# Order of VectorE's work between two recurrence heads and in a group's first pair of output tiles, and the place where the transfers of the down weights are issued

## The chip, the cores and the metric

The kernel runs on one core of one Trainium2 chip. TensorE multiplies matrices (its weight loads overlap its products), VectorE and ScalarE work element by element, GpSimd does the same for one step of the weights, and the DMA engines bring the weights from HBM. The metric is device microseconds of one execution, of which the median of several is taken. The execution whose trace is read here is a single one, so its own time stands beside the median.

## The reference

Two transformer blocks follow one another on 512 tokens of width 1024. The second block is built of two layers and works on 528 tokens (16 learned ones stand in front). Its layers are what the change touches: a gated linear recurrence with four heads, and a feed-forward of width 4096 with a squared ReLU.

```python
def chunk_step(S, inp):                      # hgrn2, one chunk, all heads
    q_c, k_c, v_c, lf_c = inp
    b = jnp.cumsum(lf_c, axis=2)
    o_inter = jnp.einsum('bhtk,bhkv->bhtv', q_c * jnp.exp(b), S)
    ...
    A = jnp.einsum('bhtk,bhtsk,bhsk->bhts', q_c, decay, k_c)
    o_intra = jnp.einsum('bhts,bhsv->bhtv', A, v_c)
    S_new = jnp.exp(b_last[:, :, 0, :])[..., None] * S + jnp.einsum(
        'bhsk,bhsv->bhkv', k_c * jnp.exp(b_last - b), v_c)
    return S_new, o_inter + o_intra
...
for l in range(DEPTH_2):
    ...
    x = x + mix @ w_out[l]
    h2 = rms_norm(x, norm2_g[l])
    x = x + jnp.square(jax.nn.relu(h2 @ w_ff1[l])) @ w_ff2[l]
```

## The kernel before

The program is written engine by engine, and the order of the instructions on each engine is the order in which they stand in the code; semaphores alone tie the engines together. No scheduler moves anything. Every float32 product is made of three products of a rounded lead and a rest: for a chunk of weights (128 x 1024) ScalarE writes the lead (`wh`, L1259), GpSimd subtracts it from the chunk and so writes the rest (`wl`, L604), and TensorE then multiplies lead by lead, lead by rest and rest by lead (L691 to L693).

**The recurrence heads.** Each layer goes through four heads in `recur`. For a head TensorE works off five levels of pair products, 3 to 7 (`pair_products`, L962 and L972; a level waits for `level_ready`, which VectorE's `level_operands` gives at L2448), then transposes keys (L1051, L1053), updates the state (L1058), forms the outputs (L1068, L1070; waits for `state_ready`), sums their squares (L1075) and spreads the inverse norms over the partitions (L1082; waits for `inv_ready`). Between these steps it works on other projections in slices called tiles, 32 of them for a head, so that it does not stand still while VectorE prepares the next step: `fill(FILL_LEVEL)` is 3 tiles ahead of each level, then 3, 2, 4, 4, 3 and 1. On VectorE `fill` takes the results of those tiles that end a unit: `values` at the 24th tile and `output_gates` at the 32nd, and, in the fourth head, a product into `acc` (L2609) at every fourth tile, which also frees a PSUM bank.

VectorE prepares the next head inside the present one: `prepare_keys` (a memset, L2544, and L2547), `prepare_decays` (L2551, L2553 and two levels of `level_up`), `base_inverses` (L2436 and L2437, reciprocals), `level_operands(BASE, h + 1)` (four products, L1931), and `level_up(BASE)` (two). What it does for the present head there is the state (L2641, L2644), `invert` (L1998), the scaling by the spread norms (L2666, L2667, then `v_ready`) and `zc`. Three pieces of that stretch are wanted much later: `rest_of_output(h - 1)` (`zcl`), in head 0 four operations on the convolution branch (L2638, `za`), and in heads 1 and 2 two rests of it (`zal`).

**The feed-forward by halves.** For three of four groups of hidden tiles the down projection is made as a two by two scheme with seven products instead of eight: `pair_of_tiles` makes two output tiles by STEPS = 7 steps of twelve products each (L914 to L916), four such pairs (p = 0 to 3) to a group, so 24 pairs in two layers, six of them first pairs. VectorE adds each step's result to `H` (L2145; `d_taken`), and TensorE may begin steps 2, 4 and 6 only after steps 0, 2 and 4 have been taken, since they sum onto the same bank or reuse it. In the first pair the taking of step 0 stands apart, in `beside` (L2167), called by `parts_of_pair`, because VectorE is then still making the operands of the group. Meanwhile VectorE sums the weights of the next pair: `first_sums` (L2072, L2073), `rest_of_first_sum` (L2079), `second_sum` (L2085), `third_sum` (L2091). ScalarE makes the leads of the next pair step by step (`lead_of_step`, L1345, each after `d_done` of the same step), GpSimd the rests (L618), and ScalarE's queue also issues the two transfers for the pair after the next (`fetch_pair`, L1327), which land in `dstage`; `copy_for_first_sums` (L1335) is the first that waits for them.

Of the kernel before, what the change touches and what calls it, by code (L numbers as in the profile page):

```python
# [154 lines left out]
def program(nc, xT, pT, metaT, w, w_down, w_mla, vec1, vec2, table, onehot, addmask, sink, rotary, folding, causal, pairs, out):  # L155
    ctx = ExitStack()
    with ctx:
# [1087 lines left out]
        def _(act):  # L1245
# [121 lines left out]
            def feed_forward_by_halves(tok, layer, summed=None):  # L1367

                for g in range(FF_GROUPS - 1):
# [10 lines left out]
                    for pair in range(first, first + PAIRS):  # L1380
                        for step in range(STEPS):
                            act.wait_ge(d_done, step_count(pair, step))
                            if pair + 1 < FF_PAIRS * (layer + 1):
                                lead_of_step(pair + 1, step)
                            if step == 2 and pair + 2 < FF_PAIRS * (layer + 1):
                                fetch_pair(pair + 2)
# [531 lines left out]
        def _(dve):  # L1918
# [183 lines left out]
            def parts_of_pair(k, tok, beside):  # L2102
# [17 lines left out]
                dve.drain().then_inc(sum_raw, 1)  # L2120
                dve.scalar_tensor_tensor(raw[3], raw[1], -1.0, tok.half(x1, 0), ALU.mult, ALU.subtract)
                dve.drain().then_inc(sum_raw, 1)
                if k == PAIRS - 1:
                    beside(2 * k)
# [7 lines left out]
            def pair_of_tiles(dst, pair, p, tok, following):  # L2132
# [3 lines left out]
                for step in range(STEPS):  # L2136
# [9 lines left out]
                    if following and step == 0:  # L2146
                        first_sums(pair + 1)
                    if following and step == 1:
                        rest_of_first_sum(pair + 1)
                    if following and step == 2:  # L2150
# [321 lines left out]
            for layer in range(LAYERS):  # L2472
# [142 lines left out]
                def recur(h):  # L2615
# [15 lines left out]
                    if h > 0:  # L2631
                        rest_of_output(h - 1)
                    if following:
                        prepare_keys(h + 1)
                    if h == 0:
                        dve.wait_ge(lnsig_ready, n.next(lnsig_ready))
                        for t in range(CONV_TILES):
                            dve.scalar_tensor_tensor(za[:, t, :], za[:, t, :], col2("ln_b", t), zsq[t], ALU.add, ALU.mult).then_inc(za_whole, 1)  # L2638
# [8 lines left out]
                    fill(FILL_KEYS + FILL_UPDATE + FILL_OUTPUT)  # L2647
                    fill(FILL_SUMS)
                    if following:
                        prepare_decays()  # L2650
                    invert(T2)
# [5 lines left out]
                    if 1 <= h < 3:  # L2657
                        for t in (2 * h - 2, 2 * h - 1):
                            dve.wait_ge(za_lead, n.next(za_lead))
                            less(zal[:, t, :], za[:, t, :], zah[:, t, :].bitcast(F32)).then_inc(za_ready, 1)  # L2660
                    if following:
                        base_inverses()
# [9 lines left out]
                    if following:  # L2672
                        level_operands(BASE, h + 1)
# [3 lines left out]
                    else:  # L2677
                        dve.drain()
                    fill(FILL_LAST)
# [362 lines left out]
```

## Time and profile before

| what | value |
|---|---|
| median of 3 runs | 2777.66 us (2774.75 to 2782.16) |
| the profiled execution | 2783.37 us, span 2781.6 us |
| TensorE busy | 2647.5 us, 95% of the span |
| VectorE, ScalarE, GpSimd busy | 1578.2, 1085.4, 983.5 us |
| mean granted TensorE clock | 0.973 |
| DMA | 215.27 MB, 77 GB/s over the span |

The span runs from the first to the last instruction; the profiled execution took 1.8 us more than that. TensorE is busy for almost all of it, so the places that matter are those few where it stands still, and the engine named as the one that ended its wait. Half of full clock is 1.2 GHz, full clock 2.4 GHz; the profile tells the granted clock of each stretch as a share of the full one.

### The profile page before, as it was taken

What the parts mean: (1) busy time and instruction counts of PE and PEld (TensorE: products, weight loads), DVE (VectorE), ACT (ScalarE), POOL (GpSimd) and SP (SyncE); (2) the same over time, 40 slices, a digit from 0 to 9 for tenths busy, and PEclk for the clock granted to TensorE, in tenths of its full rate; (3) what the DMA queues carried; (4) which work ended last, traced back from release to release, by engine and by line L of the source; (5) the groups of instructions that cost most, each with busy time, mean ns of one, the idle gap of its engine ahead of it and who ended that gap; (6) DMA issues with size and microseconds to landing.
All of it is one profiled execution on the core that took longest, in us unless ns stands there. A gap on an engine that the chain in (4) does not pass through costs nothing.

```text
span 2781.6 us, 43947 instructions
## 1 busy us (share of the span) xinstructions
PE 2647.5 (95%) x16728; PEld 2340.0 (84%) x16728; DVE 1578.2 (57%) x2426; ACT 1085.4 (39%) x1800; POOL 983.5 (35%) x492
## 2 busy tenths in 40 slices
PE   7998999999899998999999999999989999999998
PEld 5787678888699998888999999989977777788887
DVE  5665523224489885544375663599883353566642
ACT  4445423323442433443345543323324342454532
POOL 2111344444324221112456544443221113564554
PEclk9998999999999999999999999999999899999999
DMA  5220232323222121101322321222111112332223
GB/s 151 64 85 24 68 108 91 98 90 98 68 75 92 54 61 50 45 24 46 122 92 92 107 84 62 90 91 77 54 54 48 31 39 76 121 99 91 91 69 114
DMA packets 61757, 215.27 MB, mean 77 GB/s; under 512 B 8144, under 2 KB 8144, under 8 KB 61584
## 3 DMA queue, kind: packets, MB, share of 16 engines
q1 hardware_dynamic: 49280, 173.63, 19.8%
q10 hardware_dynamic: 11936, 37.99, 4.1%
q8 instruction: 123, 2.02, 0.3%
q0 software_dynamic: 368, 1.23, 0.1%
q14 instruction: 50, 0.41, 0.0%
HBM read 210.65 MB, written 2.16 MB: 77 GB/s over the span
## 4 chain that ended last, share of the span: by engine, by line
PE 38%; issue 26%; POOLq 13%; DVE 11%; DVEq 6%; POOL 2%; ACT 2%; DMA 1%; ACTq 0%
POOLq L605 13%; PE ps L691 9%; PE ps L692 8%; PE ps L693 8%; DVE ps L2529 3%; DVEq L2518 3%; PE ps L1121 2%; PE ps L674 2%; POOL dl L618 2%; DMA dstage<-w_down 1%; PE ps L1096 1%; PE ps L914 1%; PE ps L915 1%; PE ps L916 1%; PE ps L972 1%
## 5 line engine op out<-in xcount | busy, mean ns | idle before, releaser
L604 POOL TENSOR_TENSOR wl<-stage,wh 128x1024 fp32r<-128x1024 f32 x326 | 791.3, 2427 | 1698.6 <-ACT wh L1259 1696.7
L691 PE MATMUL ps<-Uh,wh 128*128 128x264 f32 (+1 forms) x2640 | 894.3, 339 | 29.4 <-DVE Ul L1937 11.7
L692 PE MATMUL ps<-Ul,wh 128*128 128x264 f32 (+1 forms) x2640 | 865.3, 328 | 0.0
L693 PE MATMUL ps<-Uh,wl 128*128 128x264 f32 (+1 forms) x2640 | 862.9, 327 | 0.0
L1259 ACT ACTIVATE wh<-stage 128x1024 fp32r<-128x1024 f32 x326 | 345.4, 1059 | 1047.2 <-PE ps L693 1040.2
L691 PEld LDWEIGHTS ps<-Uh,wh 128*128 128x128 f32 x2640 | 503.5, 191 | 91.3 <-POOL wl L604 12.9
L693 PEld LDWEIGHTS ps<-Uh,wl 128*128 128x128 f32 x2640 | 502.2, 190 | 42.7
L692 PEld LDWEIGHTS ps<-Ul,wh 128*128 128x128 f32 x2640 | 503.9, 191 | 40.1 <-issue 2.4
L2529 DVE SCALAR_TENSOR_TENSOR ps<-arena,v,ps 128x528 f32<-128x528 f32 x232 | 167.9, 769 | 8.3
L692 PE MATMUL ps<-HIDl,wh 128*128 128x512 f32 (+1 forms) x448 | 162.8, 363 | 0.0
L693 PE MATMUL ps<-HIDh,wl 128*128 128x512 f32 (+1 forms) x448 | 162.1, 362 | 0.0
L691 PE MATMUL ps<-HIDh,wh 128*128 128x512 f32 (+1 forms) x448 | 161.9, 361 | 0.0
L618 POOL TENSOR_TENSOR dl<-dstage,dh 128x512 fp32r<-128x512 f32 x96 | 124.2, 1312 | 55.3 <-ACT dh L1345 52.9
L1937 DVE SCALAR_TENSOR_TENSOR HIDl<-relu,HIDh 128x512 fp32r<-128x512 f32 (+1 forms) x48 | 83.2, 1733 | 78.9 <-ACT HIDh L1308 78.9
L914 PE MATMUL ps<-sumh,dh 128*128 128x264 f32 (+1 forms) x384 | 109.7, 286 | 18.9 <-issue 14.1
L915 PE MATMUL ps<-suml,dh 128*128 128x264 f32 (+1 forms) x384 | 108.6, 283 | 0.0
L916 PE MATMUL ps<-sumh,dl 128*128 128x264 f32 (+1 forms) x384 | 108.2, 282 | 0.0
L2145 DVE TENSOR_TENSOR H<-H,ps 128x264 f32<-128x264 f32 (+1 forms) x162 | 67.8, 423 | 69.8 <-PE ps L916 66.0
L691 PEld LDWEIGHTS ps<-HIDh,wh 128*128 128x128 f32 x448 | 84.2, 188 | 14.5
L692 PEld LDWEIGHTS ps<-HIDl,wh 128*128 128x128 f32 x448 | 84.1, 188 | 14.0
L693 PEld LDWEIGHTS ps<-HIDh,wl 128*128 128x128 f32 x448 | 84.2, 188 | 13.6
L1937 DVE SCALAR_TENSOR_TENSOR sumraw<-relu 128x264 f32<-128x264 f32 (+1 forms) x48 | 72.0, 1500 | 40.0 <-ACT relu L1354 40.0
(366 smaller groups left out, 4812.4 us busy)
## 6 DMA issues: line engine op xcount, KB each, us to landing
stage<-w SPq DMA_DIRECT2D x326, 512.0 KB, 3.6
dstage<-w_down ACTq DMA_DIRECT2D x48, 512.0 KB, 4.4
arena<-bias_rows ACTq DMA_DIRECT2D x16, 448.0 KB, 5.4
arena<-w_mla ACTq DMA_DIRECT2D x8, 384.0 KB, 3.1
H<-xT SPq DMA_DIRECT2D x8, 256.0 KB, 7.0
out<-H ACTq DMA_DIRECT2D x8, 256.0 KB, 2.8
arena<-pT SPq DMA_DIRECT2D x1, 512.0 KB, 8.4
arena<-causal POOLq DMA_DIRECT2D x1, 320.0 KB, 3.3
```

The lines of the kernel that those rows point to most:

```text
L604: pool.tensor_tensor(wl[:, j, :], stage[:, j, :], wh[:, j, :].bitcast(F32), ALU.subtract).then_inc(w_split, 1)
L605: pool.drain().then_inc(stage_free[j], 1)
L618: pool.tensor_tensor(tiles4(dl[step][:, :]), step_source(pair, step), tiles4(dh[step][:, :].bitcast(F32)), ALU.subtract).then_inc(d_split, 1)
L691: pe.matmul(dst, w_lead, tok.part(a_lead, h), start=(k == 0), stop=False)
L692: pe.matmul(dst, w_lead, tok.part(a_rest, h), start=False, stop=False)
L693: mm = pe.matmul(dst, w_rest, tok.part(a_lead, h), start=False, stop=(k == len(acts) - 1))
L914: pe.matmul(dst, w_lead, a_lead, start=(k == 0 and not onto), stop=False, skip_group_check=onto)
L915: pe.matmul(dst, w_lead, a_rest, start=False, stop=False, skip_group_check=onto)
L916: mm = pe.matmul(dst, w_rest, a_lead, start=False, stop=(k == PAIRS - 1), skip_group_check=onto)
L1259: act.activation(wh[:, slot, :], stage[:, slot, :], ACT.Copy).then_inc(w_lead_ready, 1)
L1937: return dve.scalar_tensor_tensor(dst, a, 1.0, b, ALU.mult, ALU.subtract)
L2529: dve.scalar_tensor_tensor(sums, x, wk, sums, ALU.mult, ALU.add)
```

## The change

It has three parts. In `recur` (VectorE) the fills of the key, update and output stages move: the fill for the keys goes ahead of `prepare_keys`, `prepare_decays` ahead of the values, `base_inverses` ahead of `invert`, and `level_operands(BASE, h + 1)` ahead of the wait for the spread norms. `rest_of_output`, the four `za` operations of head 0 and the two `zal` of heads 1 and 2 move to the end of the head, behind `level_up(BASE)` and ahead of the last tile's fill. In the feed-forward's first pair (p = 0) VectorE takes step 0 ahead of one more operand sum (`raw[3]`), and does the sums of the next pair's weights two steps or one step later. On ScalarE the transfers for the pair after the next are issued behind the lead of step 1 instead of behind that of step 2, in every pair.

```diff
-                            if step == 2 and pair + 2 < FF_PAIRS * (layer + 1):
+                            if step == 1 and pair + 2 < FF_PAIRS * (layer + 1):
                                 fetch_pair(pair + 2)
...
+                if k == PAIRS - 1:
+                    beside(2 * k)
                 dve.scalar_tensor_tensor(raw[3], raw[1], -1.0, tok.half(x1, 0), ALU.mult, ALU.subtract)
                 dve.drain().then_inc(sum_raw, 1)
-                if k == PAIRS - 1:
-                    beside(2 * k)
...
-                    if following and step == 0:
+                    if following and step == (2 if p == 0 else 0):
                         first_sums(pair + 1)
-                    if following and step == 1:
+                    if following and step == (3 if p == 0 else 1):
                         rest_of_first_sum(pair + 1)
-                    if following and step == 2:
+                    if following and step == (3 if p == 0 else 2):
                         second_sum(pair + 1)
...
-                    if h > 0:
-                        rest_of_output(h - 1)
+                    fill(FILL_KEYS)
                     if following:
                         prepare_keys(h + 1)
...
-                    fill(FILL_KEYS + FILL_UPDATE + FILL_OUTPUT)
-                    fill(FILL_SUMS)
                     if following:
                         prepare_decays()
+                    fill(FILL_UPDATE + FILL_OUTPUT)
+                    if following:
+                        base_inverses()
+                    fill(FILL_SUMS)
                     invert(T2)
...
                     if following:
-                        base_inverses()
+                        level_operands(BASE, h + 1)
                     fill(FILL_SPREAD)
                     dve.wait_ge(spread_done, n.next(spread_done))
...
                         level_up(BASE)
                     else:
                         dve.drain()
+                    if h > 0:
+                        rest_of_output(h - 1)
+                    if h == 0:
+                        dve.wait_ge(lnsig_ready, n.next(lnsig_ready))
+                        for t in range(CONV_TILES):
+                            dve.scalar_tensor_tensor(za[:, t, :], za[:, t, :], col2("ln_b", t), zsq[t], ALU.add, ALU.mult).then_inc(za_whole, 1)
+                    if 1 <= h < 3:
+                        for t in (2 * h - 2, 2 * h - 1):
+                            dve.wait_ge(za_lead, n.next(za_lead))
+                            less(zal[:, t, :], za[:, t, :], zah[:, t, :].bitcast(F32)).then_inc(za_ready, 1)
                     fill(FILL_LAST)
```

VectorE at the end of head 1, from the inverse norms to the first operands of level 4 of head 2, before. (`small` holds the inverse norms, `HID` the level operands, the two lines with `ps` are the scaling, L2429 is `output_gates`.)

```order
L1998 RECIPROCAL small<-small 88x6
L1937 SCALAR_TENSOR_TENSOR zal<-arena,zah 128x528 x2
L2436 RECIPROCAL HID<-arena 128x66x4
L2437 RECIPROCAL HID<-arena 128x66x4
L2666 SCALAR_TENSOR_TENSOR arena<-arena,v_69,ps 128x440
L2667 SCALAR_TENSOR_TENSOR arena<-arena,v_69,ps 128x88
L1931 SCALAR_TENSOR_TENSOR HID<-arena 128x66x4 x2
L1931 SCALAR_TENSOR_TENSOR HID<-HID,arena 128x66x4 x2
L1931 SCALAR_TENSOR_TENSOR arena<-arena 128x528
L1931 SCALAR_TENSOR_TENSOR arena<-arena 128x66x4 x2
L2429 TENSOR_TENSOR arena<-ps,HID 128x528
L1931 SCALAR_TENSOR_TENSOR HID<-arena 128x33x8 x2
```

The same place on VectorE now (L2659 and L2660 are the lines that were L2666 and L2667).

```order
L1998 RECIPROCAL small<-small 88x6
L1931 SCALAR_TENSOR_TENSOR HID<-arena 128x66x4 x2
L1931 SCALAR_TENSOR_TENSOR HID<-HID,arena 128x66x4 x2
L2659 SCALAR_TENSOR_TENSOR arena<-arena,v_69,ps 128x440
L2660 SCALAR_TENSOR_TENSOR arena<-arena,v_69,ps 128x88
L1931 SCALAR_TENSOR_TENSOR arena<-arena 128x528
L1931 SCALAR_TENSOR_TENSOR arena<-arena 128x66x4 x2
L1937 SCALAR_TENSOR_TENSOR zcl<-arena,zch 128x528
L1937 SCALAR_TENSOR_TENSOR zal<-arena,zah 128x528 x2
L2429 TENSOR_TENSOR arena<-ps,HID 128x528
L1931 SCALAR_TENSOR_TENSOR HID<-arena 128x33x8 x2
```

The reciprocals have gone ahead of the inverse norms, the four operands of level 3 ahead of the scaling, and `zcl` and `zal` stand between `level_up` and the operands of level 4.

VectorE in the first pair of a group, before: the last operands of the group (`sumraw`, `suml`, `blockl`), the taking of the steps (`H`), and the sums of the next pair's weights (`s3raw`, `ps`, `dl_104`, `dstage`).

```order
L2119 SCALAR_TENSOR_TENSOR sumraw<-sumraw,relu 128x264
L2121 SCALAR_TENSOR_TENSOR sumraw<-sumraw,relu 128x264
L2167 TENSOR_TENSOR H<-H,ps 128x264
L1937 SCALAR_TENSOR_TENSOR suml<-sumraw,sumh 128x264
L1937 SCALAR_TENSOR_TENSOR blockl<-relu,blockh 128x2x264
L1937 SCALAR_TENSOR_TENSOR suml<-sumraw,sumh 128x2x264
L2072 TENSOR_TENSOR s3raw<-ps,dstage 128x512
L2073 TENSOR_TENSOR ps<-ps,dstage 128x512
L2145 TENSOR_TENSOR H<-H,ps 128x264
L2079 TENSOR_TENSOR dl_104<-ps,dh_97 128x512
L2145 TENSOR_TENSOR H<-H,ps 128x264
L2085 TENSOR_TENSOR dstage<-ps,dstage 128x512
```

The same place on VectorE now (L2123 is the line that was L2121).

```order
L2119 SCALAR_TENSOR_TENSOR sumraw<-sumraw,relu 128x264
L2167 TENSOR_TENSOR H<-H,ps 128x264
L2123 SCALAR_TENSOR_TENSOR sumraw<-sumraw,relu 128x264
L1937 SCALAR_TENSOR_TENSOR suml<-sumraw,sumh 128x264
L1937 SCALAR_TENSOR_TENSOR blockl<-relu,blockh 128x2x264
L1937 SCALAR_TENSOR_TENSOR suml<-sumraw,sumh 128x2x264
L2145 TENSOR_TENSOR H<-H,ps 128x264 x2
L2072 TENSOR_TENSOR s3raw<-ps,dstage 128x512
L2073 TENSOR_TENSOR ps<-ps,dstage 128x512
L2145 TENSOR_TENSOR H<-H,ps 128x264
L2079 TENSOR_TENSOR dl_104<-ps,dh_97 128x512
L2085 TENSOR_TENSOR dstage<-ps,dstage 128x512
```

Steps 0, 1 and 2 are taken earlier, and the taking of step 4 (the next row in either, not shown) still stands behind L2085.

ScalarE in the same pair, before (`dh_96`, `dh_97`, `dh_98` are the leads of steps 0, 1 and 2 of the next pair):

```order
L1345 ACTIVATE dh_96<-dstage 128x512
L1345 ACTIVATE dh_97<-ps 128x512
L1345 ACTIVATE dh_98<-dstage 128x512
L1327 DMA dstage<-w_down 128x1024 x2
L1345 ACTIVATE dh_99<-dstage 128x512
```

And now:

```order
L1345 ACTIVATE dh_96<-dstage 128x512
L1345 ACTIVATE dh_97<-ps 128x512
L1327 DMA dstage<-w_down 128x1024 x2
L1345 ACTIVATE dh_98<-dstage 128x512
L1345 ACTIVATE dh_99<-dstage 128x512
```

The two issues have passed the lead of step 2, which waits for L2085.

## Rows read from the trace of the kernel before

**Rows 1.** The page, part 1: busy time, share of the span, instructions.

```profile
PE 2647.5 (95%) x16728; PEld 2340.0 (84%) x16728; DVE 1578.2 (57%) x2426; ACT 1085.4 (39%) x1800; POOL 983.5 (35%) x492
```

**Rows 2.** Waits of TensorE: line, releaser: us in total, times, longest.

```profile
PE ps L962 <- DVEq L2448: 17.1, 6, 2.9
PE ps L914 <- issue: 14.1, 12, 1.6
...
PE ps L691 <- DVE arena L2609: 5.0, 2, 2.5
...
PE ps L914 <- DVE H L2145: 4.7, 6, 1.6
...
PE ps L1068 <- DVEq L2646: 2.3, 2, 1.1
```

**Rows 3.** Timeline of TensorE, heads: start, us, instruction, [idle before, releaser].

```profile
967.10 1.47 PE L1082 MATMUL ps<-ident,small 88*128 88x88 f32 x12
...
974.38 0.20 PE L962 MATMUL ps<-HID 128*16 128x16 f32 x2 [2.85 <-DVEq L2448]
...
1076.83 0.39 PE L691 MATMUL ps<-zah,wh 128*128 128x264 f32 x1 [2.50 <-DVE arena L2609]
...
1093.88 0.46 PE L674 MATMUL ps<-arena 128*128 128x264 f32 x1 [0.83 <-DVE arena L2609]
```

**Rows 4.** Stretches from level 3 to level 4: length, busy times, clock, DMA, GB/s.

```profile
935.10:938.50 3.40, 3.40 (x30) 3.24 (x28) 2.82 (x7) 0.00 (x0) 0.00 (x0) 1.00 0.17 67
974.30:979.30 5.00, 4.92 (x28) 4.83 (x28) 4.33 (x9) 0.64 (x1) 0.00 (x0) 0.66 0.28 103
```

**Rows 5.** Timeline of VectorE between head 0 and head 1.

```profile
954.23 2.80 DVE L2638 SCALAR_TENSOR_TENSOR arena<-arena,v 128x528 f32<-128x528 f32 x4
...
965.57 0.77 DVE L2653 SCALAR_TENSOR_TENSOR arena<-arena,v 64x528 f32<-64x528 f32 x1
966.35 0.50 DVE L2655 TENSOR_SCALAR arena<-arena,v 128x528 f32<-128x528 f32 x1
...
970.30 0.57 DVE L2666 SCALAR_TENSOR_TENSOR arena<-arena,v,ps 128x440 f32<-128x440 f32 x1
970.79 0.30 DVE L2667 SCALAR_TENSOR_TENSOR arena<-arena,v,ps 128x88 f32<-128x88 f32 x1
971.21 2.30 DVE L1931 SCALAR_TENSOR_TENSOR HID<-arena 128x264 f32<-128x264 f32 x2
973.44 0.77 DVE L1931 SCALAR_TENSOR_TENSOR HID<-HID,arena 128x264 f32<-128x264 f32 x2
974.32 1.57 DVE L1931 SCALAR_TENSOR_TENSOR arena<-arena 128x528 f32<-128x528 f32 x3
976.04 0.71 DVE L2429 TENSOR_TENSOR arena<-ps,HID 128x528 f32<-128x528 f32 x1
```

**Rows 6.** Timeline of GpSimd between head 0 and head 1.

```profile
970.51 2.37 POOL L604 TENSOR_TENSOR wl<-stage,wh 128x1024 fp32r<-128x1024 f32 x1 [9.45 <-ACT wh L1259]
```

**Rows 7.** Timeline of TensorE, second group of layer 0, first pair and next.

```profile
1559.48 0.36 PE L914 MATMUL ps<-sumh,dh 128*128 128x264 f32 x1 [0.82 <-issue]
...
1564.04 0.36 PE L914 MATMUL ps<-sumh,dh 128*128 128x264 f32 x1 [1.42 <-issue]
...
1574.78 0.36 PE L914 MATMUL ps<-sumh,dh 128*128 128x264 f32 x1 [0.30 <-DVE H L2145]
```

**Rows 8.** Timeline of VectorE in the same stretch.

```profile
1558.94 0.43 DVE L2167 TENSOR_TENSOR H<-H,ps 128x264 f32<-128x264 f32 x1
...
1563.52 0.42 DVE L2145 TENSOR_TENSOR H<-H,ps 128x264 f32<-128x264 f32 x1
1564.70 0.69 DVE L2085 TENSOR_TENSOR dstage<-ps,dstage 128x512 f32<-128x512 f32 x1 [0.76 <-POOL dl L618]
```

**Rows 9.** Timeline of ScalarE in the same stretch.

```profile
1565.51 1.00 ACTq L1327 DMA_DIRECT2D dstage<-w_down  x2
...
1570.91 0.60 ACT L1335 ACTIVATE ps<-dstage 128x512 f32<-128x512 f32 x1 [1.25 <-DMA dstage<-w_down]
```

More of the change, by code:

```diff
@@ L2630, in recur @@
                     dve.drain().then_inc(a_ready, 1)
-                    if h > 0:
-                        rest_of_output(h - 1)
+                    fill(FILL_KEYS)
                     if following:
                         prepare_keys(h + 1)
[L2635 to L2638, printed above, removed]
                     dve.wait_ge(upd_done, n.next(upd_done))
@@ L2656, in recur @@
                         dve.drain()
[L2657 to L2660, printed above, removed]
                     if following:
-                        base_inverses()
+                        level_operands(BASE, h + 1)
                     fill(FILL_SPREAD)
@@ L2671, in recur @@
                         dve.drain()
-                    if following:
-                        level_operands(BASE, h + 1)
                     times(zc[:, h, :], oT, gs).then_inc(zc_whole, 1)
```

## The prediction

> **What bounds the kernel now.** TensorE does: the page gives it 95% of the span [rows 1]. So I read its waits first: what a change elsewhere can bring is TensorE's idle time, and what the clock loses behind it. Two kinds of wait stand out there and both lie where the change works [rows 2]: six of 2.85 us at the first level of the next head (L962, behind VectorE's L2448), and, in the pairs of output tiles, twelve named "issue" with 14.1 us and six with 4.7 us (L914). Then come 5.0 us in two for L2609 and 2.3 us in two for the state. Next I went to the timelines of the engines around one wait of each kind [rows 3, 5, 6] and [rows 7 to 9], where the reader is to see which piece of VectorE's work ends last, and what stands ahead of it although nobody waits for it yet. Last I read the granted clock behind such waits [rows 4]. From level 3 to level 4 a head takes 3.40 us at full clock (2.4 GHz) and 5.00 us where the clock has fallen to 1.2 GHz for a part of it after TensorE's wait of 2.85 us: 1.6 us more. Five of the six waits at L962, and both for L2609, are followed by such a stretch, seven in all.
>
> The execution profiled took 2783.37 us (span 2781.6, 1.8 around it), 5.7 above the median of 2777.66. All sums below are gains in microseconds in that execution, taken off the median at the end.
>
> **The seams between heads.** Before, the operands of level 3 of the next head (the rows at 971.21 and 973.44) come behind the scaling at 970.30, so TensorE, which is there at 974.38 - 2.85 = 971.53, waits [rows 3, 5]. Now they come ahead of the scaling, and the wait at level 3 goes: TensorE reaches it 2.96 after the spread norms are done (967.10 + 1.47 = 968.57), VectorE has the operands before and needs only the scaling, 0.79, for `v_ready`. What is late next is level 4, because VectorE's total work is the same and now more of it stands between the spread and level 4. TensorE gets to level 4 after 2.96 + 3.40 = 6.36 us.
>
> Head 0 to 1, VectorE from the end of the spread: it comes about 1.0 late (0.77 and 0.50 for the two rotary operations and 1.5 for the four operands stand between inverse and scaling, 3.0 with the drains; TensorE needs 1.47 for the spread and some half a microsecond to come to it; an estimate), then scaling 0.79, drain 0.12, `zc` and `level_up` 1.57 and 0.1, the four `za` 2.80, `output_gates` 0.71, the two operands of level 4 0.77 [rows 5]: 7.9. To this comes GpSimd. Two operations that take 0.77 at 973.44 took 2.30 at 971.21, where GpSimd's split ran from 970.51 for 2.37 [rows 5, 6]; the PSUM readers beside it (970.30, 970.79) were not slowed. TensorE's last tile starts that split in each seam at the same distance, 1.9 behind the spread, so one of the moved operations, all of them from SBUF to SBUF, meets it: 1.5 as in the row up to the whole 2.4; I take 2.1, an operation that starts with it. Sum 10.0, less 6.36: a wait of 3.6 at level 4, in place of 2.85 at level 3.
>
> That this lands on the moved work is what the Trainium skill would say too: "SBUF — State Buffer", section "SBUF: two separate sides", has VectorE (with two SBUF inputs) and GpSimd share one pair of ports as an exclusive lock, held for the whole instruction by whoever came first. It speaks against putting the uncritical work there, right behind the split's start; the rows at 971.21 and 970.51 agree, with 1.5 us lost.
>
> Head 1 to 2: not late; instead of `za` one `zcl` and two `zal`, 0.70 each as a fourth of the `za` row (same shape): 6.2 + 2.1 = 8.3, a wait of 1.9. Head 2 to 3: here a product of the fourth head comes first that needs the bank which `output_gates` frees. VectorE has that after 8.3 - 0.77 = 7.5; TensorE asks for it one level and one tile after level 3, 3.40 less two tiles of 0.74 (four tiles make the 2.96), at 2.96 + 1.9 = 4.9: a wait of 2.6. Inside head 3 the L2609 for the tile in the key stage now goes ahead of the state, and the wait of 2.50 for it [rows 3] goes whole; in its place a `zcl` is gone from there, so the state is not later. `za` leaves the way of head 0's state, and that wait of 1.15 goes (`za` is 2.80 long). On the far side, `zcl` of head 2 now stands ahead of the last L2609, for which TensorE waits already, 0.83 [rows 3]: 0.6 lost, or up to 2.4 if GpSimd's split catches that too; its start lies so near that I keep both.
>
> A layer: before 1.15 + 3 x 2.85 + 2.50 = 12.2; after 3.6 + 1.9 + 2.6 + 0.6 = 8.7; gain 3.5, for two layers 7.0. The clock: seven stretches before; I let it fall behind the waits of 3.6 and 2.6 and not behind 1.9, four stretches: 3 x 1.6 = 4.8 more. Bounds: all seven stay (0), or none is left (11.2). Heads together 11.8.
>
> **A group's first pair.** Step 2 waits until step 0 is taken. L2167 moves to where L2121 was, by that operation and its drain, 0.55: the wait of 0.82 becomes 0.27 [rows 7, 8]. `raw[3]` is 0.35 later by this, and with it ScalarE's copy of it and the last chunk's split on GpSimd; its other reader is no later, as it waits for a longer copy.
>
> Step 4 waited 1.42 for step 2 to be taken, which stood behind the weights' sums and L2079 (L2145 at 1563.52). Now steps 1 and 2 are taken first. Seven steps lie between 1564.04 and 1574.78 - 0.30, 1.49 each; step 3 ends at 1559.48 - 0.55 + 2 x 1.49 = 1561.9, and VectorE, done with the operands at some 1561.0, has taken both at 1561.8. That wait goes.
>
> What is late next is step 6, which waits until step 4 is taken. That L2145 still stands behind L2085, and L2085 waits for GpSimd (1564.70, idle 0.76 before it [rows 8]), where nothing got faster; with the 0.35 it starts at 1565.05, and L2145 ends at 1566.1. TensorE is there at 1561.9 + 2 x 1.49 = 1564.9: a new wait of 1.25, where before there was none, since TensorE came 2.1 later. Zero and 2.0 are its bounds: zero if GpSimd comes forward with the rest, 2.0 if its chunk split is pushed further.
>
> In the next pair step 4 waits because L1335 waits for the down weights: 1570.91 - 1565.51 = 5.4 from issue, and from L1335 to step 4 3.87 [rows 7, 9]. Now ScalarE issues after the lead of step 1, at about 1563.65 (both takings until 1561.8, two sums and drain 1.3, the lead 0.6). Landing 1569.05, L1335 behind the last lead at 1569.4, step 4 possible at 1573.3; TensorE, ahead by 0.85, gets there at 1566.15 + 5 x 1.49 = 1573.6. The waits of 0.30 to 1.6 (4.7 in six) go but for some 0.5. ScalarE's two issues, 1.0 [rows 9], stand where it waited for L2085 anyway, 1565.05 + 0.69 against 1563.65 + 1.0, so they cost nothing; without that cover they would cost up to 1.0 of ScalarE's time a pair, of which TensorE feels nothing while the rests are ready a step ahead. For SP's and GpSimd's queues nothing moves.
>
> Six groups: before 14.1 + 4.7 = 18.8, after 6 x (0.27 + 1.25) + 0.5 = 9.6. Gain 9.2.
>
> **Sum.** 7.0 + 4.8 + 9.2 = 21.0, so 2783.4 becomes 2762.4, and the median 2777.66 becomes 2757.
>
> **Rivals.** *Step 6 does not wait.* For it: GpSimd's split starts early enough if ScalarE's copy of `raw[3]` isn't on its way; against it: the 0.76 in the row. It gives 6 x 1.25 = 7.5 more: 2749.
> *GpSimd does not hold the moved work.* The split would have to fall beside PSUM readers or idle time. 2.1 in each of six seams, 12.6, and a stretch or two of half clock: 2742. Only the distance of 1.9 speaks against it, and that in every seam. It is the case in which the rule of the port lock would not bite; where that rule holds, it is out.
> *The seams give nothing.* VectorE's work between two heads is as long as before; if its waits for the inverse and for ScalarE do not shrink, what leaves level 3 comes back in full at level 4 and behind, the clock falls as often, and `zcl` meets the split at the far end (2 x 1.8). Then the heads bring 0 or lose 3: 2769 to 2773, with 9.2 from the pairs.
> *Slower: the issues in ScalarE's queue.* `fetch_pair` waits until the last rest of the pair before is made; now it does so ahead of the lead of step 2, in 20 pairs. If GpSimd is later than ScalarE there, lead, rest and product of the next pair wait. It decides once the delay passes the some 2 us that ScalarE idles for L2085 and the lead that the rests have; then 1.5 us a pair, 30 us, takes more than all gains: 2787. Against it: 5 of 10.4 us a pair in which ScalarE has nothing to do.
>
> **How the numbers follow.** The forecast with its bounds (2750 to 2766) 0.52; step 6 not waiting 0.15; GpSimd not holding 0.08; the seams giving nothing 0.20; slower 0.05. The range of 8 in 10 leaves out the slower case, the upper part of the fourth and the lower of the third: 2743 to 2770. About 0.3%, 8.3 us, is what a measurement of this kernel can tell from no change; below 2769.3 lie the first three cases and a third of the fourth: faster 0.81; the rest of the fourth and a little of the last, 0.15; slower 0.04.
>
> **What would show it.** L962 no longer among TensorE's waits with 2.8, but L972 or L962 with waits of some 3.6 and 1.9 at level 4 and one of 2.6 at a unit of the fourth head, behind VectorE; no wait for L2609 of 2.5; in the groups one wait of 0.3 and one of 1.25, the latter at step 6 behind L2145, and L2085 still behind GpSimd. The prediction is wrong in size if level 4 is reached without a wait, or if VectorE's operations behind the spread are not held by L604; wrong in sign if ScalarE's leads come later than TensorE's steps.

## The result, and the profile after

The changed kernel takes 2773.28 us (median of 20 runs, 2768.03 to 2776.81), the kernel before in the same number of runs 2781.22. The ratio is 0.9972, with a 95% interval of 0.9965 to 0.9978: 7.8 us less, 6.1 to 9.7 by the interval. The forecast was 20.7 below its median, 2757, in a range of 2743 to 2770. So the sign was right and the size was not: the gain is 0.28%, which lies within the 0.3% to which the prediction gave 0.15. The time itself lies 3.3 above the upper end of the range; the kernel before, too, measures 3.6 more than the median of three runs, 2777.66, from which the forecast started.

The page of the changed kernel, part 1, answers to [rows 1]: TensorE is as busy as before and a little more, in a shorter span.

```profile
PE 2652.4 (96%) x16728; PEld 2345.4 (85%) x16728; DVE 1578.3 (57%) x2426; ACT 1083.2 (39%) x1800; POOL 984.7 (36%) x492
```

TensorE's waits in the changed kernel (total us, times, longest) answer to [rows 2].

```profile
PE ps L962 <- DVEq L2448: 11.1, 4, 3.8
...
PE ps L691 <- DVE zal L1937: 7.8, 2, 3.9
PE ps L914 <- DVE H L2145: 7.2, 7, 1.2
...
PE ps L674 <- DVE arena L2609: 2.9, 2, 1.5
...
PE ps L914 <- issue: 2.0, 6, 0.6
```

The twelve waits of the first pairs named "issue" have shrunk from 14.1 to 2.0, the 2.3 for the state and the 5.0 at L691 for L2609 are gone. At L962 four waits stand where there were six, and a pair of 3.9 us is new, for `zal`. The timeline of TensorE shows where they lie (start, length, instruction, idle before).

```profile
978.31 0.21 PE L962 MATMUL ps<-HID 128*16 128x16 f32 x2 [3.75 <-DVEq L2448]
...
1017.83 0.20 PE L962 MATMUL ps<-HID 128*16 128x16 f32 x2 [1.81 <-DVEq L2448]
...
1054.20 0.59 PE L691 MATMUL ps<-zah,wh 128*128 128x264 f32 x1 [3.89 <-DVE zal L1937]
...
1563.02 0.36 PE L914 MATMUL ps<-sumh,dh 128*128 128x264 f32 x1 [0.27 <-issue]
...
1570.09 0.36 PE L914 MATMUL ps<-sumh,dh 128*128 128x264 f32 x1 [0.98 <-DVE H L2145]
```

The first three are the seams between heads: level 4 of the second and of the third head, and the first unit of the branch in the fourth. The last two are steps 2 and 6 of a group's first pair. VectorE's timeline of the changed kernel, in the first seam and at the third, answers to [rows 5]:

```profile
969.63 0.67 DVE L2659 SCALAR_TENSOR_TENSOR arena<-arena,v,ps 128x440 f32<-128x440 f32 x1
970.22 0.30 DVE L2660 SCALAR_TENSOR_TENSOR arena<-arena,v,ps 128x88 f32<-128x88 f32 x1
970.64 3.29 DVE L1931 SCALAR_TENSOR_TENSOR arena<-arena 128x528 f32<-128x528 f32 x3
974.02 2.80 DVE L2675 SCALAR_TENSOR_TENSOR arena<-arena,v 128x528 f32<-128x528 f32 x4
976.75 0.70 DVE L2429 TENSOR_TENSOR arena<-ps,HID 128x528 f32<-128x528 f32 x1
977.36 0.77 DVE L1931 SCALAR_TENSOR_TENSOR HID<-arena 128x264 f32<-128x264 f32 x2
...
1053.44 1.32 DVE L1937 SCALAR_TENSOR_TENSOR zal<-arena,zah 128x528 fp32r<-128x528 f32 x2
1054.68 0.70 DVE L2429 TENSOR_TENSOR arena<-ps,HID 128x528 f32<-128x528 f32 x1
```

and GpSimd's row there to [rows 6]:

```profile
970.14 2.37 POOL L604 TENSOR_TENSOR wl<-stage,wh 128x1024 fp32r<-128x1024 f32 x1 [8.14 <-ACT wh L1259]
```

`zc` and `level_up`, 1.57 before [rows 5], take 3.29 beside the split: 1.72 lost. The two PSUM readers ahead of them (L2659, L2660) lose 0.1 at most (0.67 and 0.30 for 0.57 and 0.30). Behind them `za` and `output_gates` stand ahead of level 4's operands, which are done at 978.13; TensorE has waited 3.75.

Now the clock. These are the stretches from the first L962 of a layer to the end of its heads, both layers, first of the kernel before, then of the changed one (window, length, busy times of TensorE, its loads, VectorE, ScalarE and GpSimd, granted clock, DMA share, GB/s):

```profile
935.20:1101.00 165.80, 151.12 (x1198) 145.89 (x1197) 128.62 (x212) 53.29 (x84) 38.04 (x16) 0.97 0.17 55
1941.00:2107.20 166.20, 151.23 (x1102) 139.81 (x1101) 129.31 (x212) 53.33 (x84) 38.03 (x16) 0.96 0.17 55
```

```profile
935.60:1101.00 165.40, 152.90 (x1198) 147.81 (x1197) 127.42 (x210) 53.41 (x84) 38.85 (x16) 0.95 0.17 54
1943.50:2109.10 165.60, 152.91 (x1101) 141.77 (x1100) 129.48 (x212) 53.41 (x84) 38.72 (x16) 0.94 0.17 55
```

Length less busy time is TensorE's waiting: 14.7 and 15.0 before, 12.5 and 12.7 after, 2.2 less a layer. But the same products now take 1.7 us more of TensorE, at a lower granted clock: the stretches at half clock (1.2 GHz) that the trace records add up to 10.2 and 13.7 us before and to 17.1 and 20.5 after. A head stage is 0.4 and 0.6 us shorter, and that is all. The two feed-forward stages (first to last product of the pairs) went from 225.6 and 220.4 to 221.0 and 215.4, 9.6 together. VectorE there, in the first pair of the second group, answers to [rows 8]:

```profile
1562.48 0.43 DVE L2167 TENSOR_TENSOR H<-H,ps 128x264 f32<-128x264 f32 x1
...
1567.69 0.69 DVE L2079 TENSOR_TENSOR dl<-ps,dh 128x512 fp32r<-128x512 f32 x1
1568.91 0.69 DVE L2085 TENSOR_TENSOR dstage<-ps,dstage 128x512 f32<-128x512 f32 x1 [0.53 <-POOL dl L618]
1569.52 0.42 DVE L2145 TENSOR_TENSOR H<-H,ps 128x264 f32<-128x264 f32 x1
```

The taking of step 4 (1569.52) stands behind L2085, which waits for GpSimd; hence the 0.98 at step 6.

### The profile page after: what moved, and what is told of

Read it like the earlier page. It is cut to its first block, busy times and chain, and to the rows that moved or that the text cites. A ratio compares the mean times of both kernels' runs of the same rounds, so it can differ in the third digit from the quotient of the medians.

```text
span 2773.2 us, 43947 instructions
## 1 busy us (share of the span) xinstructions
PE 2652.4 (96%) x16728; PEld 2345.4 (85%) x16728; DVE 1578.3 (57%) x2426; ACT 1083.2 (39%) x1800; POOL 984.7 (36%) x492
## 4 chain that ended last, share of the span: by engine, by line
PE 50%; issue 26%; POOLq 13%; DVE 5%; POOL 3%; DVEq 2%; ACT 1%; DMA 0%; ACTq 0%
POOLq L605 12%; PE ps L691 12%; PE ps L692 12%; PE ps L693 12%; POOL dl L618 3%; PE ps L1121 2%; PE ps L674 2%; PE ps L972 1%; PE ps L1096 1%; PE ps L914 1%; PE ps L915 1%; PE ps L916 1%; DVE arena L1931 1%; PE ps L1112 1%; DVEq L2448 1%
## 5 line engine op out<-in xcount | busy, mean ns | idle before, releaser
L691 PE MATMUL ps<-Uh,wh 128*128 128x264 f32 (+1 forms) x2640 | 896.8, 340 | 27.7 <-DVE Ul L1937 10.4
L691 PEld LDWEIGHTS ps<-Uh,wh 128*128 128x128 f32 x2640 | 505.9, 192 | 90.3 <-issue 13.3
L691 PE MATMUL ps<-HIDh,wh 128*128 128x512 f32 (+1 forms) x448 | 161.9, 361 | 0.0
L691 PEld LDWEIGHTS ps<-HIDh,wh 128*128 128x128 f32 x448 | 84.2, 188 | 14.5
```

What stands on the lines that cost most here:

```text
L691: pe.matmul(dst, w_lead, tok.part(a_lead, h), start=(k == 0), stop=False)
```

## The experiments

Ratios are against the kernel before; 0.001 is 2.8 us. "Waits" are the idle times of TensorE in front of single instructions, added up over a head stage; they come out a little below length less busy time (14.4 and 14.7 before, 12.2 and 12.4 after). "Half clock" is the sum of the stretches at half clock there.

### Each half of the change alone

The feed-forward part and the fetch alone (`recur` as before):

> Only the pairs of output tiles are changed, and the fetch; the heads stand in the order of before. Theory A (the pairs give what the two traces show, 4.6 and 5.0 us in the two feed-forward stages): 9 to 10 us faster than before, ratio 0.9965, and the head stages keep waits of 14.4 and 14.7 us. Theory B (part of the 9.6 is luck of two executions, whose attention stages differ by 6 us one way and 5 the other): 4 us, 0.9985.

Ratio 0.9971 (0.9959 to 0.9983), 8.1 us; head stages as before (waits 14.4 and 14.6, half clock 10.2 and 13.7), feed-forward stages 221.0 and 214.7. Theory A holds, and B's 0.9985 lies outside the interval.

The order in `recur` alone:

> Only the order of VectorE's work between two heads is changed. Theory A (2.2 us of waits saved in a layer, and given back by 6.8 us more at half clock, of which half is lost): 1 us faster to 2 us slower, ratio 0.9997 to 1.0007, half-clock time in the two head stages 17 to 21 us each against 10 and 14 before. Theory B (the prediction's terms, 7.0 of waits and 4.8 of clock): 11.8 us faster, 0.9958.

Ratio 0.9995 (0.9986 to 1.0004): not to be told from no change. Theory A holds for the time; half clock, 13.7 and 17.1, is at or under the lower end of its 17 to 21. Waits are 12.2 and 12.5. In this and three more executions with the same heads half clock came to 31 or 34 us in the two layers, in the changed kernel's own to 38; with the heads of before it was 24 in both executions. So the changed order costs 7 to 14 us more at half clock, and the changed kernel's profiled execution is at the upper end. In the four others the two head stages together are 1.3 to 3.0 us shorter than before, in that one 1.0.

### Which wait the fourth head has

```diff
-                    if 1 <= h < 3:
-                        for t in (2 * h - 2, 2 * h - 1):
+                    if h == 1:
+                        for t in range(CONV_TILES):
                             dve.wait_ge(za_lead, n.next(za_lead))
```

> The changed kernel with all four rests of za (zal) taken behind head 1, and none behind head 2. Theory A (the first unit of the branch waits for the rests of za themselves): the wait of 3.9 us at the start of the fourth head goes to under 0.5, the one at level 4 of the third head rises by two operations of 0.62 from 1.8 to some 3.1; waits 2.6 less in a layer. Theory B (as predicted: a bank that output_gates frees): the wait only shrinks by the same 1.24, to 2.6, and names output_gates; waits in a layer unchanged. Time: A 2 to 9 us faster than the changed kernel, as one stretch of half clock goes or not; B within 2.

Ratio 0.9942 (0.9928 to 0.9956), 8 us below the changed kernel. TensorE's waits in the first layer's heads:

```profile
PE ps L962 <- DVEq L2448: 6.8, 2, 3.7
...
PE ps L691 <- DVE arena L2429: 1.2, 1, 1.2
```

The wait for `zal` is gone, and the one at level 4 of the third head is 3.0, as A had it. But 1.2 of waiting remain in its place, for `output_gates` (L2429) and the bank it frees. So both theories hold one behind the other: the first unit wants `zal` of tiles 2 and 3, and only what comes after it wants the bank. The time fell by more than the waits, 1.4 a layer: half clock went to 6.8 and 13.7.

### The clock, priced alone

Products that nobody reads are put into TensorE's waits, so that it works there but gets no operand earlier.

```diff
+                        if level == BASE and h == 3:
+                            keep_warm(4, 8)
                         fill(FILL_LEVEL)
+                        if level == BASE + 1:
+                            keep_warm(4, (0, 8, 4, 0)[h])
```

> The changed kernel, with products of 256 columns whose result nobody reads put into TensorE's waits between heads: 8 ahead of level 4 of the second head, 4 ahead of level 4 of the third, 8 ahead of the fourth head's first unit. Nobody waits less for VectorE. Theory A (the waits cost their own length and, behind them, 3.4 to 6.8 us each at half clock): half-clock time in a head stage falls from 17 and 20 us to 3 to 7, and the time by 10 to 14 us against the changed kernel. Theory B (the clock falls in the head stage for other reasons than these waits): half-clock time stays, time the same or up to 2 us longer.

Ratio 0.9919 (0.9906 to 0.9933), some 15 us below the changed kernel. Theory A holds. The head stages:

```profile
937.00:1098.10 161.10, 157.13 (x1237) 149.89 (x1236) 128.92 (x212) 53.34 (x84) 38.81 (x16) 0.99 0.18 57
1933.80:2093.80 160.00, 156.15 (x1142) 143.54 (x1141) 128.49 (x212) 53.45 (x84) 38.70 (x16) 0.99 0.18 57
```

The clock is 0.99 where it was 0.95 and 0.94, and nothing else of the kernel was changed: the head stages are 9.9 us shorter for 30.8 us less at half clock (37.6 to 6.8), 0.32 us for each. The same in the kernel before, six products in each of its six waits of 2.85:

```diff
                 pe.wait_ge(pair_free[b], n.next(pair_free[b]))
+                keep_warm(4 + b, warm)
                 pe.wait_ge(level_ready, n.next(level_ready))
```

> The kernel before, with six products of 256 columns whose result nobody reads put into each of its six waits of 2.85 at level 3. It prices the clock behind these waits as the prediction did not: five of its seven half-clock stretches in the head stages stand behind them (17 of 24 us). Theory A (a us at half clock costs 0.32 us of time, as the same filling of the changed kernel's waits gave 9.9 us for 30.8): 5 to 6 us below the kernel before. Theory B (the prediction's price, 1.6 us for a stretch): 8 us. Theory C (these waits do not cause the stretches): nothing.

```profile
934.40:1096.30 161.90, 154.77 (x1234) 147.88 (x1233) 126.54 (x212) 53.31 (x84) 38.02 (x16) 1.00 0.18 56
1940.00:2102.80 162.80, 155.34 (x1138) 142.85 (x1137) 126.29 (x212) 53.32 (x84) 38.05 (x16) 0.99 0.17 56
```

Ratio 0.9986 (0.9976 to 0.9995), 3.9 us; in the trace 7.3 of the head stages, for 20.5 us at half clock, 0.36 each. The interval of the timed 3.9, 1.4 to 6.7, holds theory A and neither B's 8 nor C's nothing; in the trace the clock is somewhat dearer than A has it, and one stretch more than the five that were named went with them.

The Trainium skill, "TensorE: Matmul & The Clock Gate", section "Terms", puts the penalty at about the throttled time times the share of the clock that is missing, which is 0.5 here. The two traces have 0.32 and 0.36. In the changed kernel 6.1 of the 37.6 us at half clock lie in the waits themselves and cost nothing there (a stretch from 977.40 begins 0.9 before the wait ends at 978.31). In the kernel before only 0.2 of 24 do. There level 3 to 4 of the second head takes 4.98 us, and 3.42 with the waits filled, 1.56 for a stretch of 3.4; but the whole head, from one level 3 to the next, takes 39.41 against 38.15, only 1.26 more. Some of the loss is made up on the way; where stays open.

### The moved work elsewhere

`za`, `zal` and `zcl` leave the seam (their lines at the head's end go, not shown) and stand behind the operands of levels 4 to 6 of the next head:

```diff
                         level_up(level)
                         fill(FILL_LEVEL)
+                        behind_level(level, h)
...
+                def behind_level(level, h):
+                    if level == BASE + 1 and h == 1:
...
+                        for t in range(CONV_TILES):
+                            dve.scalar_tensor_tensor(za[:, t, :], za[:, t, :], col2("ln_b", t), zsq[t], ALU.add, ALU.mult).then_inc(za_whole, 1)
+                    if level == BASE + 2 and h == 2:
+                        rest_of_output(0)
+                    if level in (BASE + 2, BASE + 3) and h == 1:
+                        rest_of_branch(level - BASE - 2)
+                    if level == BASE + 1 and h == 2:
+                        rest_of_branch(2)
+                        rest_of_branch(3)
+                    if level == BASE + 1 and h == 3:
+                        rest_of_output(1)
```

> The changed kernel with the moved work (za, zal, zcl) taken out from between a head's spread and the next head's level 4, and put behind VectorE's operands of levels 4 to 6 of the next head, where those operands were ready 3 to 4.5 us before TensorE came. Theory A (nobody waits for that work soon, so only its place makes the waits): the waits of 3.75 and 1.8 at level 4 and of 3.9 for zal fall to under 1 us each, half-clock time in a head stage from 17 and 20 us to 3 to 8, time 22 to 32 us below the changed kernel. Theory B (VectorE's work is what a head lasts, so what leaves level 4 comes back at levels 5 to 7 or at the state): waits of 2 to 3 us appear there, time at most 10 us below the changed kernel.

Ratio 0.9945 (0.9932 to 0.9957), 7.5 us below the changed kernel, which is within B's 10. For the waits, too, theory B is right: they fell only from 12.2 and 12.4 to 10.6 and 10.4, and stand at levels 4 to 6 now, none longer than 2.2.

```profile
PE ps L972 <- DVEq L2448: 7.1, 5, 2.2
PE ps L962 <- DVEq L2448: 1.1, 1, 1.1
```

For the clock theory A is right: half clock is 3.4 us a layer.

```profile
934.80:1094.60 159.80, 148.92 (x1198) 143.01 (x1197) 130.11 (x212) 53.30 (x84) 38.65 (x16) 0.99 0.18 57
1937.20:2095.60 158.40, 147.72 (x1102) 136.82 (x1101) 127.92 (x212) 53.36 (x84) 38.78 (x16) 0.99 0.19 57
```

What VectorE itself waits for in the second head of this kernel (969 to 1010) says why:

```profile
DVE arena L2465 <- issue: 1.0, 5, 0.2
DVE arena L2656 <- PE ps L1058: 0.5, 1, 0.5
DVE arena L2544 <- issue: 0.3, 1, 0.3
```

It has work almost without a break, so a piece that leaves one place makes the next one late. And the new places meet GpSimd too: a `zal`, 0.7 by itself, took 2.74 beside its split.

```profile
980.56 2.63 POOL L604 TENSOR_TENSOR wl<-stage,wh 128x1024 fp32r<-128x1024 f32 x1 [9.15 <-ACT wh L1259]
...
981.01 2.74 DVE L1937 SCALAR_TENSOR_TENSOR zal<-arena,zah 128x528 fp32r<-128x528 f32 x1
```

Then `zcl` of heads 0 and 1 moved on into head 3, where VectorE waits 3.2 us for the spread, in the kernel that has this edit and the one on step 4 further down:

> The kernel with both edits, and the rests of zc of heads 0 and 1 (two operations of 0.70) moved out of heads 2 and 3 to where VectorE waits 3.2 us for head 3's spread. Theory A (VectorE has nothing but work from head 0's level 3 to head 2's spread, 0.5 us of idle a head, so TensorE's waits there fall only by what leaves that stretch): the wait of 2.2 at level 6 of the third head falls by some 0.7 to 1.5, that of 0.65 at the fourth head's first units goes; 1.2 to 2.0 us a layer, time 2 to 4 us below the kernel with both edits. Theory B (the order decides, not the amount): a wait as long appears elsewhere, no change.

Ratio 0.9919 (0.9906 to 0.9932), 22 us below the kernel before: the intervals of this kernel and of the changed one do not touch, so it beats both. Of A's steps the one at level 6 held (2.2 to 1.5), the one at the fourth head did not (0.66 stayed, and it is `output_gates` and its bank that the trace names there). Against the kernel with both edits the two head stages are 3.8 us shorter (318.1 to 314.3); some 1.1 of that are waits, and the rest goes with the clock: 6.8 us at half clock there, none here.

```profile
934.60:1092.20 157.60, 147.53 (x1198) 141.57 (x1197) 129.44 (x212) 53.29 (x84) 38.61 (x16) 1.00 0.19 58
1927.80:2084.50 156.70, 146.37 (x1101) 135.28 (x1100) 128.88 (x212) 53.26 (x84) 38.42 (x16) 1.00 0.18 58
```

### Only the operands ahead of the spread

```diff
                     if following:
                         base_inverses()
+                        dve.drain()
+                        level_operands(BASE, h + 1)
                     fill(FILL_SPREAD)
...
-                    if following:
-                        level_operands(BASE, h + 1)
                     times(zc[:, h, :], oT, gs).then_inc(zc_whole, 1)
```

> The feed-forward of the changed kernel, and in the heads only one edit to the order of before: the operands of level 3 go ahead of the wait for the spread norms; za, zal, zcl, the reciprocals and the fills stay where they were. Theory A (VectorE's work from head 0 to head 2 is the bound, the place of each piece only says how the wait is cut up): the waits of 2.85 at level 3 go, shorter ones of 1 to 2 come at level 4, waits of a head stage 10 to 13 us against 14.4 and 14.7, half-clock time at most 10 us; 13 to 19 us below the kernel before. Theory B (the tail behind the spread is what costs, and not amount): waits of a head stage under 8 us, 20 us or more below the kernel before.

Ratio 0.9990 (0.9981 to 0.9998): the pairs' gain less a loss in the heads. Both theories missed. The waits rose to 16.8 and 17.4, six of them 3.7 long at level 3, now for the drain behind the scaling (L2671):

```profile
PE ps L962 <- DVEq L2671: 22.1, 6, 3.8
```

Before them VectorE itself waits. In the kernel before it does so in the third head (1005 to 1045) at:

```profile
DVE arena L2429 <- ACT HID L1653: 2.3, 1, 2.3
DVE arena L2465 <- issue: 1.0, 5, 0.2
```

It stands 2.3 us in front of `values` (which shares the line L2429 with `output_gates`) until ScalarE has the sigmoid, while `prepare_decays`, which could go on, is queued behind it. The kernel with the operands alone has the same 2.3. In the changed kernel that row is gone, as `prepare_decays` goes first. The operands moved alone make the scaling late instead. That it is the earlier `prepare_decays` which brings VectorE to the spread in time, and not the reciprocals, which the changed order moves too, was not tried by itself.

### The first pair and the fetch

Step 4's taking ahead of L2085:

```diff
-                    if following and step == (3 if p == 0 else 2):
+                    if following and step == (4 if p == 0 else 2):
                         second_sum(pair + 1)
```

> The changed kernel with L2085 of a group's first pair put behind the taking of step 4. Theory A (step 6 waits because that taking stands behind L2085, which waits for GpSimd): the six waits of 0.95 to 1.15 at step 6 vanish, L2085 starts no later than before since GpSimd ends as late, time 5.5 to 6.5 us below the changed kernel. Theory B (ScalarE's lead of that sum and GpSimd's rests come later, and the next pair waits): waits of up to 1 us at the next pair's step 2 or 3, time within 2 us of the changed kernel.

Ratio 0.9971 (0.9960 to 0.9981): no gain, theory B, at other steps than it named. The waits at step 6 are gone; in their place the second pair waits 0.54 at step 1 and 0.37 at step 4. The feed-forward stages stay at 221.0 and 215.0. VectorE (first pair to second, second group):

```profile
1565.03 0.69 DVE L2091 TENSOR_TENSOR s4raw<-ps,dstage 128x512 f32<-128x512 f32 x1 [1.77 <-ACT ps L1339]
1565.64 1.28 DVE L2145 TENSOR_TENSOR H<-H,ps 128x264 f32<-128x264 f32 x3
```

Three takings now stand in a row behind `third_sum` (L2091), which waits for ScalarE. The edit together with the moved tail brought 0.9941 (0.9928 to 0.9954), no more than the tail alone:

> The edits of the two kernels before the last together (tail behind level 4, step 4 taken first). Theory A: gains add up, as they lie in different stages: 28 to 38 us below the changed kernel, some 35 to 45 below the kernel before. Theory B: at most 10 us below the changed kernel.

The fetch back at its old place, all else changed:

```diff
-                            if step == 1 and pair + 2 < FF_PAIRS * (layer + 1):
+                            if step == 2 and pair + 2 < FF_PAIRS * (layer + 1):
```

> The changed kernel with the down weights' transfers begun at the product they had before. Theory A (as predicted, the fetch takes 0.3 to 1.6 us of waiting a group at the second pair's step 4): these six waits come back, 3 to 5 us in all, time 3 to 5 us above the changed kernel. Theory B (TensorE comes to that step later now, by the wait at step 6, so that the transfers are in time anyway): no waits, time within 1 us.

Ratio 1.0008 (0.9997 to 1.0020), 10 us above the changed kernel; feed-forward stages 225.5 and 220.2, as long as in the kernel before. Theory A in kind, twice its size. In the first layer's pairs:

```profile
PE ps L914 <- DVE H L2145: 6.9, 6, 1.4
PE ps L914 <- issue: 1.2, 3, 0.6
```

Three of the six are the 0.98 at step 6; the others, 1.3 to 1.4, are the second pair's step 4. And the fetch alone, the order as before:

> The changed kernel with the order in a group's first pair as before, and only the fetch one product earlier. With the order alone (the fetch late) the feed-forward stages lasted 225.5 and 220.2 us, as long as before (225.6, 220.4), and with both 221.0 and 215.4. Theory A (the fetch takes away the second pair's wait of 0.3 to 1.6, the order's gain is a small one of its own): waits of 0.8 and 1.4 a group in the first pair, none in the second, stages 0.8 to 1.0 us a group shorter than before, 4 to 5.5 us in six; the time 4 to 5 us above the changed kernel. Theory B (the fetch is the whole gain): stages as short as in the changed kernel, time within 1.5 of it.

Ratio 0.9969 (0.9957 to 0.9981). By the time it is theory B, within 1 us of the changed kernel; A's 4 to 5 more do not show. By the stages it is nearer to A: they are 223.6 and 216.3, 6.1 shorter than before and 3.5 longer than in the changed kernel, with the first pair's waits of 0.8 and 1.4 there and none in the second. In the first layer's pairs:

```profile
PE ps L914 <- issue: 7.2, 6, 1.5
```

So by the stages the order alone brings 0.3 of the 9.6, the fetch alone 6.1: what the first pair wins is lost again at the second, as long as its weights land as late. The timed runs show what the fetch brings (10 us); the 3.5 of the order on top of it they do not.

## Why the prediction was wrong

**The seams, levels 3 and 4: right.** The wait at level 3 went and came back at level 4: 3.6 forecast, 3.75 measured, and 1.9 against 1.81. GpSimd's split met the moved work, with 1.72 of the forecast's 2.1, so the rival without that hold is out, and GpSimd held VectorE up where the prediction, with the Trainium skill, said it would. That the sum comes out so near is partly luck: VectorE's scaling began 1.4 behind the spread (969.63, the spread's twelve products ending at 968.21) and not 1.0, which makes up for the smaller hold.

**Seam 2 to 3: the step failed.** The prediction had 2.6 behind `output_gates`. The wait is 3.89, behind `zal` of tiles 2 and 3, which the first unit of the branch asks for (`za_ready`) ahead of the bank; the prediction had moved `zal` without asking who waits for it. The bank's wait exists behind it: 1.2 with `zal` out of the way. That is 1.3 a layer, as much as the waits missed by: a gain of 3.5 forecast, 2.2 measured. The 2.50 and 1.15 went, and 0.83 became 1.46, as the 0.6 had it.

**The clock: the step failed, and it is most of the miss.** The prediction let seven half-clock stretches become four, a gain of 4.8. There are still seven, and four of them are 6.8 us long instead of 3.4. TensorE's products take 3.5 us more for it in the two stages (by 0.32 to 0.36 a microsecond the 13.7 us more would cost some 4.5): at least 8 us between forecast and result in this one term. The error was to count stretches by a border between 1.9 and 2.6: the wait of 1.81 has one too, and the longer waits have longer ones in this execution. The price of a single stretch, 1.6, was a little high (0.36 x 3.4 = 1.2); the count was wrong. It also left out the far end: there `zcl` makes the wait for the last L2609 1.46 instead of 0.83, for which the prediction counted 0.6 and no clock. In the second layer of the changed kernel a half-clock stretch begins with the products behind it, in the first none does:

```profile
1093.90 2.91 PE L674 MATMUL ps<-arena 128*128 128x264 f32 x12 [1.46 <-DVE arena L2609]
...
2100.34 4.59 PE L674 MATMUL ps<-arena 128*128 128x264 f32 x12 [1.47 <-DVE arena L2609]
```

The four other executions with these heads have it in both layers, and the kernel with the filled waits has no other stretch left in its heads; behind the 0.83 of the kernel before there is none.

**Heads together:** 11.8 forecast, 1.0 by the stages, 1.4 by the timed run with the heads alone. It is what the third rival said, that what leaves level 3 comes back and the clock falls as often; its reason, VectorE's work is as long as before, is what the moved tail showed.

**The pairs: right, 9.2 forecast, 9.6 measured,** with 0.27 at step 2 as forecast (0.64 in the first group), nothing at step 4, 0.98 to 1.15 for 1.25 at step 6, and one wait of 0.88 left in a second pair. The rival of no wait at step 6 and the one of the issues in ScalarE's queue are out: the fetch is what makes the gain last. The shares were not separable, though: summed by itself the fetch was 4.2, and it is 6.1 or 9.3, without the order or behind it.

**The sum.** 21.0 forecast in this execution; 10.6 by these stages; 8.4 by the traces' spans. Of the 10.4 between the first two, 8.3 are the clock and 2.5 the waits in the heads, and the pairs brought 0.4 more. The 2.2 between the last two lie in stages that the change does not touch, whose half-clock time varies: the first attention stage behind the heads had 27, 31, 34 or 41 us of it in these traces, and took 363 to 369. Here it took 5.8 more than before (41 us of half clock for 27), the second 5.4 less, the stretch between the layers 1.3 more and the one ahead of the first heads 0.4. The timed 7.8 and the spans' 8.4 agree within the interval.

## What to carry to other kernels

Before a piece of work is moved on an engine that has no idle time in the stretch, ask where it will make the next wait, and how the waits will be cut up: with 1.6 and 2.0 us less of waits the heads became 5.6 and 7.2 us shorter when no single wait was longer than 2.2 us instead of 3.9. Before an operation is moved, look up every engine that waits for it, as was not done for `zal`. Price the clock in a run of its own, with products that nobody reads in the waits, before counting on it. Where two waits of one loop are fed by different sources, as the first pair by VectorE's order and the second by the transfers, undo each alone, since their gains need not add up (0.3 and 6.1 here, 9.6 together).

## What the hardware showed that was not expected

The granted clock does not follow a single wait by a fixed rule. At level 4 of the second head the same code in the first layer, with a wait of 3.7 each time, was followed by a half-clock stretch of 6.8 us in the changed kernel's execution and of 3.4 in that of the heads alone; the wait of 1.8 had a stretch in the one and none in the other; 2.85 had 3.4, and 3.65 in the run with the operands alone had 3.4 too. In the kernel with the moved tail, waits of 0.6 to 2.2 with work between them had one stretch of 3.4 in each layer (behind a 2.24 in the first, a 2.08 in the second), and with `zcl` moved on, at 2.1 and less, none. What decides between 3.4 and 6.8 stays open.

Products without a reader cost next to nothing where TensorE waits anyway (in the first of the filled waits they end 0.24 before the operand is there), and they kept the clock: 9.9 us in the changed kernel, 7.3 in the kernel before, from 40 instructions a layer or fewer.
